# Router products in four column groups, the last output unit by token tile, LayerNorm rows spread inside step 0, and transposes in the banks of w1 and w3

## What was changed

Four things are altered. In the router's products of the first three 512-column chunks, the roles are exchanged: the router weights (32 columns) are stationary, in four column groups of TensorE, one for each channel tile of the chunk, and the sums of all 256 tokens are the moving data. Their partial result (128 rows) is copied by ScalarE and folded into the logits by a product with `fold`, four identities under each other; the last chunk's products are added to it in the old way. The last unit of every `w_out` chunk runs through all of token tile 0 before token tile 1, and VectorE forms sum, statistics and aggregate tile by tile. All four `spread_rows` move into step 0, behind `j` = 3, 4, 5 and 6. In every step the gathers of groups 2 and 3 both stand behind `j` = 1, and the transposes of the hidden rows and of the one-hot matrix go to banks 0 and 1 (those of w1 and w3), not to banks 2 and 3 (those of the gathers), so that ScalarE takes the next step's gather group 1 after them. VectorE normalises the last two column groups of the sums, in place of ScalarE, and finds the overflow flag earlier.

```diff
@@ -174,6 +174,7 @@
...
         table_scratch = sb("table_scratch", [P, 2])
+        fold = sb("fold", [P, E])
         b_rt = sb("b_rt", [P, E])
...
@@ -209,6 +210,8 @@
         rows_1 = router_w[0:2 * NC, 0:CW]
+
+        logit_part = c_rstd[:, 0, :]
         gathered = area_c[:].rearrange("p k s -> p (k s)")[:, 0:KT * P].rearrange("p (k s) -> p k s", k=KT)
...
@@ -266,6 +271,13 @@
...
             return row.partition_broadcast(P)
+
+        def group_of(g, t):
+
+            half, r = divmod(g, 2)
+            rows_of = area_a[:, t, half * D // 2:(half + 1) * D // 2].rearrange("p (s k) -> p k s", s=P)
+            return (area_b[:, t, g * CW:(g + 1) * CW].rearrange("p (k s) -> p k s", k=UNIT),
+                    rows_of[:, r * UNIT:(r + 1) * UNIT])
         block = ctx.enter_context(nc.Block())
...
@@ -496,12 +508,17 @@
...
                         pe.wait_ge(in_low, GROUPS + q + 1)
-                    for k in range(UNIT):
+                    by_tile = n >= N_IN and q == UNITS - 1
+                    order = [(k, t) for k in range(UNIT) for t in range(TT)]
+                    if by_tile:
+                        order.sort(key=lambda at: at[1])
+                    for k, t in order:
                         kk = UNIT * q + k
-                        for t in range(TT):
-                            for a, b in PRODUCTS:
-                                mm = pe.matmul(o[:, t, :], in_part[a][:, kk, t * P:(t + 1) * P], w[b][:, k, :],
-                                               start=kk == 0 and a + b == 0, stop=kk == KT - 1 and a == 1)
+                        for a, b in PRODUCTS:
+                            mm = pe.matmul(o[:, t, :], in_part[a][:, kk, t * P:(t + 1) * P], w[b][:, k, :],
+                                           start=kk == 0 and a + b == 0, stop=kk == KT - 1 and a == 1)
+                        if by_tile and (k, t) == (UNIT - 1, 0):
+                            mm.then_inc(tile0_done, 1)
                     mm.then_inc(units_done, 1)
...
@@ -564,24 +581,40 @@
...
                     else:
+                        if c == NC - 1:
+                            fold_part()
                         pe.wait_ge(drained[n % 3], n // 3 + 1)
...
                     mm.then_inc(r_turned, 1)
-            def logits(c):
+            def logits_part(c):
                 if c == 0:
                     pe.wait_ge(drained[2], 4)
+                pe.wait_ge(r_kept, TT * (c + 1))
+                for j in range(CT):
+                    mm = pe.matmul(psum[j * E:(j + 1) * E, 4, 0:SEQ], w_scaled[:, CT * c + j, :],
+                                   area_d[:, CT * c + j, :], start=c == 0, stop=c == NC - 2, skip_group_check=True)
+                if c == NC - 2:
+                    mm.then_inc(part_ready, 1)
+
+            def fold_part():
+
+                pe.wait_ge(part_kept, 1)
                 for t in range(TT):
-                    pe.wait_ge(r_kept, TT * c + t + 1)
-                    for j in range(CT):
-                        k = CT * c + j
-                        mm = pe.matmul(psum[:, 4, t * E:(t + 1) * E], area_d[:, k, t * P:(t + 1) * P],
-                                       w_scaled[:, k, :], start=k == 0 and t == 0, stop=k == KT - 1,
-                                       skip_group_check=True)
-                return mm
+                    pe.matmul(psum[:, 5, t * E:(t + 1) * E], logit_part[:, t * P:(t + 1) * P], fold[:],
+                              start=t == 0, stop=False, skip_group_check=True)
+
+            def logits_rest():
+
+                for t in range(TT):
+                    pe.wait_ge(r_kept, TT * (NC - 1) + t + 1)
+                    for k in range(KT - CT, KT):
+                        mm = pe.matmul(psum[:, 5, t * E:(t + 1) * E], area_d[:, k, t * P:(t + 1) * P],
+                                       w_scaled[:, k, :], start=False, stop=k == KT - 1, skip_group_check=True)
+                mm.then_inc(logits_ready, 1)
             def spread_rows(c):
...
@@ -598,12 +631,10 @@
...
             tokens(N_IN + 1, {1: [(turn_sums, 0)]})
-            tokens(N_IN + 2, {1: [(turn_sums, 1)], 2: [(logits, 0)]})
-            tokens(N_IN + 3, {0: [(logits, 1)], 1: [(turn_sums, 2)], 2: [(logits, 2)]})
+            tokens(N_IN + 2, {1: [(turn_sums, 1)], 2: [(logits_part, 0)]})
+            tokens(N_IN + 3, {0: [(logits_part, 1)], 1: [(turn_sums, 2)], 2: [(logits_part, 2)]})
             turn_sums(3)
-            logits(3).then_inc(logits_ready, 1)
-            spread_rows(0)
-            spread_rows(1)
+            logits_rest()
             pe.wait_ge(picks_ready, 1)
...
@@ -680,34 +711,29 @@
...
                     mm.then_inc(experts_done, 1)
-                    if j < 2:
-                        if j == 0:
-                            if behind:
-                                pe.wait_ge(gt_drained, it)
-                            slot_gates(it, s)
-                        else:
-                            pe.wait_ge(slot_gates_kept, it + 1)
+                    if j == 1:
+                        if behind:
+                            pe.wait_ge(gt_drained, it)
+                        slot_gates(it, s)
                         if first:
-                            pe.wait_ge(normed, 2 * TT + TT * (3 + j))
-                        gather(it, s, 2 + j)
+                            pe.wait_ge(normed_late, 2 * TT)
+                        gather(it, s, 2)
+                        pe.wait_ge(slot_gates_kept, it + 1)
+                        gather(it, s, 3)
                     if behind and 2 <= j < 2 + NC:
                         combine(it - 1, j - 2)
-                    if first and j in (3, 5):
-                        spread_rows((j + 1) // 2)
+                    if first and 3 <= j < 3 + NC:
+                        spread_rows(j - 3)
                 if ahead:
...
                 pe.wait_ge(hidden_ready, it + 1)
-                if ahead:
-                    pe.wait_ge(gather_drained, 4 * it + 5)
                 for f in range(FT):
-                    mm = pe.transpose(psum[:, 2, f * P:(f + 1) * P], hidden[:, f * P:(f + 1) * P], ident[:])
+                    mm = pe.transpose(psum[:, 0, f * P:(f + 1) * P], hidden[:, f * P:(f + 1) * P], ident[:])
                 mm.then_inc(ht_ready, 1)
-                if ahead:
-                    pe.wait_ge(gather_drained, 4 * it + 6)
                 for t in range(TT):
-                    mm = pe.transpose(psum[:, 3, t * P:(t + 1) * P], one_hot[:, s, t, :], ident[:])
+                    mm = pe.transpose(psum[:, 1, t * P:(t + 1) * P], one_hot[:, s, t, :], ident[:])
                 mm.then_inc(gt_ready, 1)
...
@@ -785,11 +811,9 @@
             def normalise_group(g):
-                half, r = divmod(g, 2)
                 for t in range(TT):
-                    rows_of = area_a[:, t, half * D // 2:(half + 1) * D // 2].rearrange("p (s k) -> p k s", s=P)
-                    act.activation(area_b[:, t, g * CW:(g + 1) * CW].rearrange("p (k s) -> p k s", k=UNIT),
-                                   rows_of[:, r * UNIT:(r + 1) * UNIT], ACT.Identity,
+                    dst, src = group_of(g, t)
+                    act.activation(dst, src, ACT.Identity,
                                    scale=rstd[:, t, 2:3], bias=rstd[:, t, 3:4]).then_inc(normed, 1)
...
@@ -925,13 +949,15 @@
...
             bring_table(0, ACT.Sqrt)
+            act.wait_ge(part_ready, 1)
+            act.activation(logit_part, psum[:, 4, 0:SEQ], ACT.Copy).then_inc(part_kept, 1)
             keep_sums(3)
...
             act.wait_ge(scale_ready, TT * 2)
-            for g in range(UNITS):
+            for g in range(UNITS // 2):
                 normalise_group(g)
...
@@ -973,13 +999,15 @@
...
                 if ahead:
-                    keep_gathered(it + 1, (0, 1))
+                    keep_gathered(it + 1, (0,))
                 act.wait_ge(ht_ready, it + 1)
-                act.activation(hidden_t, psum[:, 2, :].rearrange("p (f s) -> p f s", f=FT),
+                act.activation(hidden_t, psum[:, 0, :].rearrange("p (f s) -> p f s", f=FT),
                                ACT.Copy).then_inc(ht_drained, 1)
                 act.wait_ge(gt_ready, it + 1)
-                act.activation(one_hot_t[:], psum[:, 3, 0:TT * P].rearrange("p (t s) -> p t s", t=TT),
+                act.activation(one_hot_t[:], psum[:, 1, 0:TT * P].rearrange("p (t s) -> p t s", t=TT),
                                ACT.Copy).then_inc(gt_drained, 1)
+                if ahead:
+                    keep_gathered(it + 1, (1,))
             act.wait_ge(s_gain, 16 * 2)
...
@@ -1210,18 +1238,25 @@
             def residual(n):
-                dve.wait_ge(units_done, UNITS * (n + 1))
                 cols = slice((n - N_IN) * CW, (n - N_IN + 1) * CW)
                 for t in range(TT):
+                    if t == 0:
+                        dve.wait_ge(tile0_done, n - N_IN + 1)
+                    else:
+                        dve.wait_ge(units_done, UNITS * (n + 1))
```

(37 more changed lines are left out.)

## The computation

```python
h = layer_norm(x, ln_in_g, ln_in_b)
mix = hybrid_mixer(h, w_in, ..., w_out)          # y = concat(y_a, y_b, y_c); y @ w_out
h = layer_norm(ALPHA * h + mix, ln1_g, ln1_b)
# grouped_moe(h)
s = sigmoid(h @ w_router)                        # 256 x 32 experts, 8 groups of 4
sel = s + b_router
g = argmax over groups of the sum of the two best sel of the group
e_idx = the two best experts of group g;  gates = s[e_idx] / sum(s[e_idx])
for each expert e, over its tokens xb:
    hb = silu(xb @ w1[e]) * (xb @ w3[e])         # w1, w3: 32 x 2048 x 512
    y[token] += gate * (hb @ w2[e])              # w2: 32 x 512 x 2048
h = layer_norm(ALPHA * h + y, ln2_g, ln2_b)
```

## Baseline

| what | before |
|---|---|
| measured, median of 3 | 1376.84 us (1372.6 to 1377.66) |
| profiled execution, its own time | 1375.04 us |
| its span | 1372.9 us |
| PE / DVE / ACT / POOL busy | 92% / 30% / 23% / 18% of the span |
| mean granted TensorE clock | 0.972 |
| weights and the rest read from HBM | 469.14 MB |
| DMA rate, the 120 us stretches from 600 to 1320 us | 427 to 428 GB/s |
| TensorE clock at 0.50 (1.2 GHz) around the router | from about 399.7 to 413.0 us |
| statistics of one 512-column tile / aggregate of one tile (DVE) | 0.70 / 0.28 us |

### One profiled run, no edit

One profiled execution on the slowest core, in us unless ns is written; L12 is line 12 of the kernel. 1 busy time (PEld: TensorE's weight loads), 2 busy tenths in 40 slices (PEclk: granted clock), 3 DMA queues, 4 the chain that ended last, 5 costly groups with the idle time before them and its releaser, 6 DMA issues.

```text
span 1372.9 us, 15741 instructions
## 1 busy us (share of the span) xinstructions
PE 1268.6 (92%) x6914; PEld 725.9 (53%) x6914; DVE 414.4 (30%) x574; ACT 319.6 (23%) x529; POOL 244.2 (18%) x62
## 2 busy tenths in 40 slices
PE   3897998999999999999999999999999999999993
PEld 2896998988864444444444444344444434444331
DVE  5635999372233120120211202011120211202026
ACT  4332332443342221112211122111112111121101
POOL 2757767656600000000000000000000000000001
PEclk7998999999989999999999999999999999999997
DMA  8463554546767999999999999999999999999991
GB/s 294 147 215 123 161 178 135 173 153 215 277 257 298 418 431 428 427 427 427 427 427 427 427 429 428 427 427 427 428 427 428 428 427 429 427 427 428 427 390 66
DMA packets 62921, 472.30 MB, mean 344 GB/s; under 512 B 7058, under 2 KB 7634, under 8 KB 37250
## 3 DMA queue, kind: packets, MB, share of 16 engines
q1 hardware_dynamic: 59568, 469.83, 83.6%
q10 hardware_dynamic: 3282, 1.43, 0.5%
HBM read 469.14 MB, written 2.10 MB: 343 GB/s over the span
## 4 chain that ended last, share of the span: by engine, by line
PE 69%; DMA 16%; DVE 10%; ACT 2%; POOL 1%; issue 1%; SPq 0%; ACTq 0%; DVEq 0%
PE psum L679 30%; PE psum L723 9%; PE psum L481 9%; DMA area_g<-in_w_dram 8%; PE psum L503 7%; PE psum L619 7%; DMA ring<-in_w_dram 6%; DVE area_g L1114 5%; PE psum L642 3%; PE psum L643 2%; POOL w_low L419 1%; ACT area_c L942 1%; DVE area_a L1192 1%; PE psum L596 1%; DVE w_low L1093 1%
## 5 line engine op out<-in xcount | busy, mean ns | idle before, releaser
L679 PE MATMUL psum<-ring,area_c 128*64 128x512 f32 x1536 | 348.3, 599 | 6.5 <-DMA ring<-in_w_dram 6.5
L419 POOL TENSOR_TENSOR w_low<-ring,w_high 128x2048 fp32r<-128x2048 f32 (+1 forms) x42 | 225.1, 5367 | 114.5 <-ACT w_high L804 114.5
L679 PEld LDWEIGHTS psum<-ring,area_c 128*64 128x64 f32 x1536 | 105.0, 137 | 207.7 <-issue 204.8
L481 PE MATMUL psum<-in_high,w_high 128*128 128x256 f32 x576 | 167.7, 291 | 24.7 <-POOL w_low L419 9.3
L942 ACT ACTIVATE area_c<-psum,gain 128x128 f32<-128x128 f32 x256 | 96.2, 456 | 359.2 <-PE psum L619 359.2
L427 POOL TENSOR_TENSOR area_b<-area_b,slot 128x1024 f32<-128x1024 f32 x1 | 3.2, 3227 | 983.6 <-ACT area_b L1004 983.6
L1379 DVE TENSOR_TENSOR area_a<-area_a,psum 128x512 f32<-128x512 f32 x64 | 43.9, 686 | 419.6 <-PE psum L643 402.3
L723 PE MATMUL psum<-ring,area_d 128*64 128x512 f32 x768 | 167.9, 593 | 0.8 <-ACT area_d L978 0.5
L481 PE MATMUL psum<-in_low,w_high 128*128 128x256 f32 x576 | 166.4, 289 | 0.0
L481 PE MATMUL psum<-in_high,w_low 128*128 128x256 f32 x576 | 166.2, 289 | 0.0
L804 ACT ACTIVATE w_high<-ring 128x2048 fp32r<-128x2048 f32 x56 | 107.0, 1914 | 185.6 <-PE psum L481 114.3
(11 more groups left out here) (174 smaller groups left out, 1127.1 us busy)
## 6 DMA issues: line engine op xcount, KB each, us to landing
ring<-in_w_dram SPq DMA_DIRECT2D x142, 2048.0 KB, 24.2
slot<-in_w_dram SPq DMA_DIRECT2D x24, 2048.0 KB, 21.5
area_g<-in_w_dram SPq DMA_DIRECT2D x24, 2048.0 KB, 26.0
ring<-in_w_in_dram SPq DMA_DIRECT2D x40, 1024.0 KB, 5.0
ring<-in_w_out_dram SPq DMA_DIRECT2D x16, 1024.0 KB, 5.1
ring<-in_w_dram SPq DMA_DIRECT2D x4, 1024.0 KB, 21.3
area_a<-in_x_dram SPq DMA_DIRECT2D x2, 1024.0 KB, 7.7
out_dram<-area_b SPq DMA_DIRECT2D x4, 512.0 KB, 2.6
```

The source lines that it names most:

```text
L419: nc.gpsimd.tensor_tensor(low[:, tiles], raw_unit(u)[:, tiles], high[:, tiles].bitcast(F32), ALU.subtract).then_inc(pool_low, 1)
L481: mm = pe.matmul(o[:, c, :], w[a][:, k, c * P:(c + 1) * P], in_part[b][:, kk, :], start=kk == 0 and a + b == 0 and c % 2 == 0, stop=kk == ...
L679: mm = pe.matmul(psum[i * CAP:(i + 1) * CAP, j // UNITS, :], gathered[:, kk, i * CAP:(i + 1) * CAP], w[i][:, r, :], start=kk == 0, stop=kk ...
```

## A guess before measuring

TensorE bounds the kernel up to 394.3 us, then the expert-weight stream, so step 0's slot release counts. Terms sum to 5.8 us there, less about 1.3 for starvation: 4.5 us faster, 1372.3 us, range 1366.5 to 1376.5.

## Timing with the edit

Change in run time: -0.35%.

The kernel after takes 1371.33 us, the median of six runs (1368.75 to 1372.43); the kernel before took 1375.96 us in its six runs. The ratio is 0.9965 with a 95% interval of 0.9953 to 0.9977: faster by 4.6 us, or 3.2 to 6.5 by the interval. The profiled execution took 1371.39 us, with a span of 1369.7 us. The kernel before was timed again beside the experiments; its medians there were 1375.08 us (29 runs), 1375.40 (23) and 1374.69 (7). Against these the kernel after would be 3.4 to 4.1 us faster, so the 4.6 us are no surer than their interval.

A forecast was written before the change was run, and what follows sets the result against it.

The forecast's parts named there:

- the moment counts at which the first half of w2 in step 0 hands its slots back: Step 0: what counts is when its slots come back, up to the half of w2 that begins at 457.20 us.
- Router blocks, put at three savings of 1.2 us: Router blocks before the last: four overlapping column groups leave about 0.5 of 1.71 us each, saving 3.6 us in all.
- Sum, statistics and aggregate tile by tile: After w_out: tile 0's sum, statistics and aggregate done under tile 1's products, saving 1.6 us.
- Spread rows moved from ahead of the ranks into step 0: Ranks start 3.7 us earlier, but two more spreads of 1.91 us return in step 0: -0.1 us at w2 release.
- Transposes no longer behind ScalarE's drain: Hidden transposes skip ScalarE's 1.50 us gather drain: some 0.7 us saved in step 0, nothing in later, stream-paced steps.
- That 5.8 us are gained at the w2 release: Sum of terms is 5.8 us; stream starves between first slots, over 9 us earlier, and later ones, giving back about 1.3.
- The other side: Without spreads TensorE idles before gathers, stays at 1.2 GHz into first expert products, stream starves further: 1380 us; slower 0.05.

## Looking back

### Why the prediction was right, and which of its steps were not

**Main cause.** The change takes 4.7 us out of the work between the first product of w_out and the first half of w2 in step 0 (158.46 us before, 153.78 after, with the 1.57 us taken off that a short stretch at 1.2 GHz at the start of w_out cost the profiled execution after), and the kernel is 4.6 us faster (1375.96 to 1371.33, with an interval of 3.2 to 6.5). Of the 4.7 us, 3.1 are the router blocks in column groups, 1.6 the sums tile by tile and 1.0 the transposes that no longer wait for ScalarE; moving the spread rows costs 0.9 (together 4.7 to within 0.1). Once w2's first half has handed its slots back, the stream of 2 MB weight transfers runs at 427 to 428 GB/s and TensorE can only follow it. Two added costs show that this path counts one to one: with the spread rows of step 0 formed twice the path grew by 15.3 us and the kernel by 15.35 (16.4 when each kernel is taken against the kernel before that was run beside it), and with the router blocks formed three times they grew by 19.8 and 20.0. And from the start of that w2 to the end, the nine profiled executions (before, after and seven variants) agree within 2 us, the cost of such low stretches in the last step taken off, while their paths differ by 24.

- **That the moment counts at which the first half of w2 in step 0 hands its slots back (the w2 release), and not the first slots handed back: right.** With the spread rows alone moved into step 0, the first slots came back 3.4 us earlier after the end of w_out and the time did not change (ratio 0.9993, 0.9985 to 1.0002). With the spread rows formed twice the first slots came back at the same distance, and the kernel took 15.35 us more. The earlier first slots still have a part in it. At the w2 release the stream ran short by only some 0.6 us before the change and by some 2.1 after it. By these rows, as an estimate that no run tested, an earlier w2 release with unchanged first slots would have gained no more than that 0.6 us in the kernel before; here the first slots came earlier too.
- **Router blocks, put at three savings of 1.2 us, 3.6 in all: nearly right on TensorE, open in the time.** The block fell from 1.71 to 0.57 us, and the unit behind it takes 0.1 us longer, so 3.1 us leave the path. The Trainium skill, "TensorEngine Tiling (Array Packing)", section "When to Use Tiling", gives this very form, the roles swapped and four column tiles, for a free dimension of 32; the trace agrees, with three times the speed. But put alone into the kernel before, the column groups made it only 1.3 us faster (0.1 to 2.5), and taken out of the full change they cost 1.9 us with a wide interval, though the path changed by 3.2 us both times. Low stretches of the clock at 1.5 to 1.8 us each, which come in some executions and not in others, are as large as the gap; that they are its cause was not shown.
- **Sum, statistics and aggregate tile by tile, 1.6 us: right.** VectorE has chosen the experts 7.49 us after the last w_out product in place of 9.07, 1.6 us sooner; alone this part made the kernel 2.1 us faster (0.7 to 3.6).
- **Spread rows moved from ahead of the ranks into step 0, -0.1 us: the sum right, a term left out.** The ranks start 3.7 us sooner and step 0 takes 3.8 us more. What was not counted is the gather behind the ranks: with no spread rows ahead of it, it began earlier, had 5.4 us to go until the clock rose in place of 3.7, and took 6.40 us in place of 5.61. So the move costs 0.9 us here. It does no harm only because the other parts pay for it.
- **Transposes no longer behind ScalarE's drain, 0.7 us, and nothing in the later steps: right, the size 0.3 too small.** From the gather to w2 step 0 takes 4.89 us in place of 5.85, 1.0 us less. TensorE's own time for a step fell from 57.1 to 55.8 us, and with this part alone in all 16 steps the ratio is 1.000 (0.9989 to 1.001): the later steps are paced by the stream.
- **That 5.8 us are gained at the w2 release, and that the stream, starved between the first slots and this release, gives 1.3 of them back: this step failed.** The first slots did come back much earlier, by 10.1 us from the start of w_out (low stretch taken off), and the stream does starve more in step 0. But it has run out of slots by the w2 release in both kernels (it fell to 328 GB/s before and to 172 and 229 after), so what it lost earlier is not added to the time once more. Nothing was given back: from w2 to the end the kernel after takes 914.0 us and the kernel before 913.9, its low stretch of 1.8 taken off. The medians by themselves, with 3.2 to 6.5 us, would not have told this from a loss of 1.3. The 5.8 us at the release, measured as 4.7, was too high by 1.1 (router blocks by 0.5, the gather at the low clock by 0.8, with 0.3 too little for the transposes). That the two errors cancelled, and the forecast of 4.5 us faster came out so close to 4.6, is luck.
- **The other side**, a clock that stays low into the expert products, did not come: the clock was back at 2.4 GHz from about 409.6 us, within the gather, and the first expert products (410.59 us) took 7.02 us for two units, as at full clock.

### What to carry to other kernels

Where a stream of transfers runs into a ring whose slots TensorE frees, look for the last release at which the stream still runs short: the time follows that one, and slots handed back earlier are worth nothing by themselves, nor is a faster step after it. Check that the stream has run out of slots by that release, as here; if it had not, an earlier idle stretch of it would count as well (this case did not test it). Add the work up to that release, moved work included, and then don't subtract starvation. Before small products are moved or doubled, read the granted clock in the rows around them; and to find a slope of a few microseconds in runs that scatter by as much, enlarge the cost instead of removing it, and read from the trace what the enlarged cost came to: here both came to about twice what was planned, since the clock fell.

### What the hardware showed that was not expected

TensorE's clock fell in stretches in which the engine was busy without a gap. With the spread rows formed twice (3.6 to 4.8 us of products over 8 partitions at a time), TensorE was busy for all of 438 to 445 us and had a granted clock of 0.51; with the router blocks formed three times in the kernel before (5.5 to 6.3 us of products of 32 columns in place of 1.7), it was busy for all of 384 to 391 us at 0.55, in the middle of the w_out products that followed. Formed once, 1.91 and 1.71 us at a time, neither made the clock fall in the traces. In the kernel before, 7.16 us of spread rows without a gap also left the clock at 0.50. The Trainium skill, "TensorE: Matmul & The Clock Gate", section "What's actually happening", says that the gate goes by how busy the engine has been recently and that it knows two states, 1.2 and 2.4 GHz. The two states agree with these traces (0.50 and 1.00). The busy share of the profile is another matter: the clock fell here with it at 100%, so it is the granted clock itself that has to be read.

The short stretches at 1.2 GHz that follow an idle TensorE (it idled 3.2 us ahead of w_out both before and after the change) come and go between executions of much the same program: of nine traces (before, after, and seven variants of them), five had one at the start of w_out, at a cost of 1.5 to 1.6 us, and four did not. Four had one in the last step, at a cost of 1.5 to 1.8 us. Such a stretch makes two single profiles differ by about a third of what this change brings, and one in each of two places by two thirds. So compare single profiles stretch by stretch, with the cost of low stretches taken off.
